# Tile 2 projected among the sampled index scores, row maxima in the last addition, key weights on GpSimd

## The chip, the cores and the metric

The kernel runs on one core of a Trainium2 chip. The core has five engines that run beside each other and wait for each other by semaphores: TensorE (PE, matrix products into PSUM), VectorE (DVE, elementwise work and reductions), ScalarE (ACT, functions and copies), GpSimd (POOL, elementwise work in SBUF) and SyncE (SP, which issues DMAs). The metric is device time in microseconds (us), the median of runs of the whole program.

## The reference

One layer of a decoder for 1024 prompt rows and 64 sampled rows (8 sequences of 8 tokens with 1024 cached positions each). The parts that the change touches, in the words of the reference:

```python
z = jnp.einsum('btd,de->bte', h, w_in)             # h = RMSNorm(x)
u_val, u_gate, q, k, v, qi, ki, wi = jnp.split(z, offs, axis=-1)
k = rope_partial(rms_norm(k.reshape(B, T, N_KV_HEADS, HEAD_DIM), k_norm_g), pos)
...
s = jnp.einsum('bthd,bsd->bths', qi, ki)           # the indexer, 16 heads of 64
score = jnp.einsum('bths,bth->bts', jax.nn.relu(s), wi)
score = jnp.where(causal[None], score, -jnp.inf)
_, sel = lax.top_k(score, topk)                    # 256 keys for each row
```

Behind it stand the attention over the selected keys, a convolution, the output projection and a gated feed-forward network, which take the second half of the time.

## The kernel before

Every engine has its program written out by hand, so that the order on each engine is the order in the code, and waits are on counted semaphores. Rows lie in nine tiles: 0 to 7 of the prompt (128 rows each) and tile 8, the 64 sampled rows (`SAMPLE`). Products of the projections are made of three matmuls (high times high, high times low, low times high; `three`, lines 1170 to 1172).

The stretch that matters runs from 320 to 460 us:

- **The prompt's indexer** ends at about 324 us. For tiles 2 to 7 and each of 16 heads, PE makes scores, ACT rectifies them, and DVE adds them up by weight in two sums, even and odd heads (line 2519). The last addition of a tile joins the two (line 2521).
- **The sampled indexer** (PE from line 1419): for each of the 8 sequences (here called entries 0 to 7) two score matmuls (line 1424), a rectification by ACT (`sample_relu`, line 1938), and a product with the weights (`weigh`, lines 1413 and 1415) that lags by one entry and sums over the entries in three PSUM banks. The semaphore `sw_mm` tells DVE that all eight are summed.
- **The selection** (DVE from line 2549). `bounds` takes for each tile the least of the first 256 scores (line 2556) and the largest of all (line 2557), as ends of an interval. In rounds 0 to 10 the interval is halved: DVE counts the scores of four tiles above the middle (line 2578), ACT those of tiles 4 and 6 in its own order (line 1951, `COUNT_ACT`), and DVE waits for ACT's counts and moves the middle. At round 5 (`JOIN`) the sampled rows join: DVE waits for `sw_mm`, copies their scores from PSUM (line 2532), and takes their bounds. ACT's program has the eight rectifications of the sampled scores between its counts: three ahead of round 0, then one after round 0, two after round 1, one each after rounds 2 and 3 (`SAMPLE_RELUS`).
- **Keys and values** (`project(3, ...)`, PE, behind the sampled indexer): the tile of the sampled rows first, then tiles 0 to 3 together, then 4 to 7. ACT copies the results to `v_tok` and `k_tok` (`take_keys_values`) between its counts. Then the queries (`project(4, ...)`), with the transposes of the keys (line 1232) ahead of tile 7's.
- **The norm of the keys**: when the selection is done, ACT squares all keys (lines 1976 and 1977, semaphore `head_sq`), DVE sums the squares and scales them (lines 2621 and 2626, `head_ms`), GpSimd takes inverse roots (lines 997 and 998, `head_rs`) while DVE makes the masks of the selection (line 2630). Then DVE multiplies the keys by their inverse roots (line 2662) and by the weights `k_norm_g` (line 2668), and rotates them (lines 2678 to 2683, `k_ready`). The queries follow on DVE.

GpSimd's own order is: the splits of weights 17 to 24 (lines 975 and 979), the inverse roots of the keys (`key_inverses`), those of the queries.

The two steps of the selection that the change alters:

```python
dve.tensor_tensor(even, even, odd, ALU.add).then_inc(acc_done, 1)          # L2521
...
dve.tensor_reduce(s_lo[0:r, k:k + 1], work[:, 0:TOPK], AX_X, ALU.min)      # L2556
ins = dve.reduce_max(s_hi[0:r, k:k + 1], work, AX_X)                       # L2557
```

Of the kernel before, what the change touches and what calls it, by code (L numbers as in the profile page):

```python
# [73 lines left out]

CHUNKS = [[], SEL, SEL, ALL, TILES]
BASE = [sum(len(c) for c in CHUNKS[:i]) for i in range(6)]

# [116 lines left out]
def rows_of(t):  # L194
    return SR if t == SAMPLE else P
# [70 lines left out]
def decoder_program(nc, A, O):  # L266

    ctx = ExitStack()
    with ctx:
# [3 lines left out]
        def sem(name):  # L273
            return ctx.enter_context(nc.semaphore(name))
# [208 lines left out]
        head_ms = sem("head_ms")  # L483
        head_rs = sem("head_rs")
        head_sq = sem("head_sq")
        k_ready = sem("k_ready")
# [464 lines left out]
        def _(pool):  # L951
# [31 lines left out]
            def row_rs(j):  # L983
# [5 lines left out]
                if j > 0:  # L989
                    pool.wait_ge(rsbc_mm, j)  # L990
                pool.tensor_tensor(diag[:, :, :], ident.unsqueeze(1).broadcast_to([P, 3, P]),
                                   rs[:, c].unsqueeze(2).broadcast_to([P, 3, P]), ALU.mult).then_inc(diag_ready, 1)

            def key_inverses():
                pool.wait_ge(head_ms, 1)
                m = SAMPLE * NKV
                pool.tensor_tensor(hk[:, 1, 0:m], hk[:, 0, 0:m], half_neg[:, 0:m], ALU.pow)
                pool.tensor_tensor(hk[0:SR, 1, m:], hk[0:SR, 0, m:], half_neg[0:SR, 0:NKV], ALU.pow).then_inc(head_rs, 1)
# [30 lines left out]
            for n in range(17, 25):  # L1029
                split(n)  # L1030
            key_inverses()
            for o in range(LATE_QUERY):
# [129 lines left out]
        def _(pe):  # L1162
# [11 lines left out]
            def last_in_bank(c, t):  # L1174

                if c == 4 and t == SAMPLE:
                    return BASE[4] + TILES.index(4) + 1
                if c < 4 and t == project_bank(c, SAMPLE):
                    return BASE[c] + 1
                b = 4 if t == SAMPLE else t  # L1180
                if b not in CHUNKS[c - 1]:
                    return None
                return BASE[c - 1] + CHUNKS[c - 1].index(b) + 1

            def project(c, n0, width_, evac):


                tiles = CHUNKS[c]
                groups = [tiles[0:1], [t for t in tiles[1:] if t < 4], [t for t in tiles[1:] if t >= 4]]
                if c == 4:  # L1190
                    groups = [[t] for t in tiles]
# [215 lines left out]
            def weigh(b):  # L1407
# [9 lines left out]
                mm.then_inc(sw_mm, 1)  # L1417

            for b in range(NS):
                pe.wait_ge(kis_in[b], 16 * NPG)  # L1420
                if b >= 2:
                    pe.wait_ge(srelu_done, b - 1)
                for j in range(2):
                    mm = pe.matmul(ps[:, 6 * (b % 2) + j, :], qis_t[half_of(b), b, :, :].rearrange("p h t -> p (h t)"),
                                   kis_t[b // 2][half_of(b), j * 512:(j + 1) * 512], start=True, stop=True)
                mm.then_inc(sidx_mm, 1)
                if b > 0:
                    weigh(b - 1)
# [357 lines left out]
        def _(act):  # L1786
# [169 lines left out]
            for i in range(ROUNDS):  # L1956
                if i < HALVINGS:
                    act.wait_ge(sel_mid, i + 1 + (i > JOIN))
                    for k in COUNT_ACT:
                        count(k)  # L1960
                if i >= JOIN:
                    act.wait_ge(sel_mid, i + 2)
                    count(NSEL)
                for b in SAMPLE_RELUS.get(i, ()):
                    sample_relu(b)
                if i == HALVINGS - 3:
                    act.wait_ge(masks_ready, 1)
                    take_keys_values(0)
                if 0 <= i - HALVINGS < 4:
                    take_keys_values(i - HALVINGS + 1)  # L1970
            for o in range(5, NT):
# [356 lines left out]
        def _(dve):  # L2328
# [169 lines left out]
            dve.wait_ge(u_out, 32)  # L2498
            dve.wait_ge(y_out, 16 * EARLY)
            for i in range(NSEL):  # L2500
                t = FIRST + i
# [18 lines left out]
                dve.wait_ge(acc_done, added(i * NI + NI - 1))  # L2520
                dve.tensor_tensor(even, even, odd, ALU.add).then_inc(acc_done, 1)  # L2521
            dve.memset(s_lo[:, :], 0.0)
            dve.memset(s_hi[:, :], 0.0)
            dve.memset(s_cnt[:, :], 0.0)
# [27 lines left out]
            def bounds(cols, first):  # L2552

                for k in range(cols.start, cols.stop):
                    work, place, r = select_tile(k)
                    dve.tensor_reduce(s_lo[0:r, k:k + 1], work[:, 0:TOPK], AX_X, ALU.min)  # L2556
                    ins = dve.reduce_max(s_hi[0:r, k:k + 1], work, AX_X)  # L2557
                link(ins)
# [98 lines left out]
            dve.sem_inc(masks_ready, 1)  # L2657
            dve.wait_ge(head_rs, 1)
            for r, t in parts:
                n = (t.stop - t.start) * NKV  # L2660
                x = k_tok[r, t, :].rearrange("p t (h d) -> p (t h) d", d=HD)
                ins = dve.tensor_tensor(x, x, hk[r, 1, t.start * NKV:t.stop * NKV].unsqueeze(2).broadcast_to(
                    [r.stop, n, HD]), ALU.mult)
            link(ins)
            for r, t in parts:
                n = (t.stop - t.start) * NKV
                x = k_tok[r, t, :].rearrange("p t (h d) -> p (t h) d", d=HD)
                ins = dve.tensor_tensor(x, x, kf[r, K_GK:K_GK + HD].unsqueeze(1).broadcast_to([r.stop, n, HD]), ALU.mult)
            link(ins)
# [617 lines left out]
```

## Time and profile before

| | |
|---|---|
| median of 3 runs | 1554.91 us (1554.4 to 1555.99) |
| the profiled execution | 1559.25 us, its span 1557.2 us |
| busy: PE, DVE | 1455.7 us (93%), 1199.1 us (77%) |
| busy: ACT, POOL | 669.7 us (43%), 790.4 us (51%) |
| mean granted TensorE clock | 0.975 of 2.4 GHz |

A row of a timeline gives the start and the length of an instruction or of several of a kind, in us from the span's start, with the engine, the line, what it writes and reads, and in brackets the idle time of the engine ahead of it and what ended that. PE's matmuls overlap by their pipeline, so the distance between starts tells their price, not the length.

### The profile page before, as it was taken

What the parts mean: (1) busy time and instruction counts of PE and PEld (TensorE: products, weight loads), DVE (VectorE), ACT (ScalarE), POOL (GpSimd) and SP (SyncE); (2) the same over time, 40 slices, a digit from 0 to 9 for tenths busy, and PEclk for the clock granted to TensorE, in tenths of its full rate; (3) what the DMA queues carried; (4) which work ended last, traced back from release to release, by engine and by line L of the source; (5) the groups of instructions that cost most, each with busy time, mean ns of one, the idle gap of its engine ahead of it and who ended that gap; (6) DMA issues with size and microseconds to landing.
All of it is one profiled execution on the core that took longest, in us unless ns stands there. A gap on an engine that the chain in (4) does not pass through costs nothing.

```text
span 1557.2 us, 30539 instructions
## 1 busy us (share of the span) xinstructions
PE 1455.7 (93%) x10161; PEld 1342.1 (86%) x10161; DVE 1199.1 (77%) x2253; ACT 669.7 (43%) x1263; POOL 790.4 (51%) x917
## 2 busy tenths in 40 slices
PE   4999998899986887799998999999999999999999
PEld 4998776637865776689998999999999999999999
DVE  7799979999986876464477777767889777677775
ACT  4200148856445654562144344344344444444442
POOL 4633211050258832026237666667678666776673
PEclk9999989999997999899999999999999999999999
DMA  7312100130154332114113322333322333332222
GB/s 218 89 29 97 54 20 15 28 95 2 56 183 114 116 116 82 33 52 168 55 35 110 108 88 81 95 99 101 99 87 81 117 98 113 101 107 96 81 81 71
DMA packets 97216, 135.01 MB, mean 87 GB/s; under 512 B 15233, under 2 KB 51329, under 8 KB 96991
## 3 DMA queue, kind: packets, MB, share of 16 engines
q1 hardware_dynamic: 95522, 133.00, 26.8%
q8 instruction: 50, 0.82, 0.2%
q10 hardware_dynamic: 1605, 0.87, 0.2%
q14 instruction: 39, 0.32, 0.1%
HBM read 121.17 MB, written 13.02 MB: 86 GB/s over the span
## 4 chain that ended last, share of the span: by engine, by line
PE 50%; POOL 16%; issue 15%; DVE 13%; ACT 4%; DMA 1%; POOLq 0%; DVEq 0%; ACTq 0%
POOL w_lo L1131 14%; PE ps L1170 14%; PE ps L1172 13%; PE ps L1171 13%; DVE mcnt L2578 2%; PE ps L1490 2%; PE ps L1478 2%; ACT rl L1912 1%; PE ps L1462 1%; PE ps L1612 1%; PE ps L1463 1%; DVE y L2457 1%; DVE acc L2519 1%; PE ps L1568 1%; DVE acc L2510 1%
## 5 line engine op out<-in xcount | busy, mean ns | idle before, releaser
L1170 PE MATMUL ps<-hi_t,w_hi 128*128 128x272 f32 (+4 forms) x1672 | 497.3, 297 | 2.9 <-POOL w_lo L1131 2.6
L1171 PE MATMUL ps<-lo_t,w_hi 128*128 128x272 f32 (+4 forms) x1672 | 495.5, 296 | 0.0
L1172 PE MATMUL ps<-hi_t,w_lo 128*128 128x272 f32 (+4 forms) x1672 | 495.2, 296 | 0.0
L1170 PEld LDWEIGHTS ps<-hi_t,w_hi 128*128 128x128 f32 (+1 forms) x1672 | 314.4, 188 | 5.0 <-POOL w_lo L1131 3.0
L1171 PEld LDWEIGHTS ps<-lo_t,w_hi 128*128 128x128 f32 (+1 forms) x1672 | 314.4, 188 | 0.6
L1172 PEld LDWEIGHTS ps<-hi_t,w_lo 128*128 128x128 f32 (+1 forms) x1672 | 314.4, 188 | 0.6
L1131 POOL TENSOR_TENSOR w_lo<-w_raw,w_hi 128x256 fp32r<-128x256 f32 x264 | 200.6, 780 | 152.3 <-ACT w_hi L2188 150.9
L1131 POOL TENSOR_TENSOR w_lo<-raw_up,w_hi 128x256 fp32r<-128x256 f32 x264 | 216.6, 841 | 112.7 <-ACT w_hi L2188 112.5
L1170 PE MATMUL ps<-f_hi,w_hi 128*128 128x272 f32 x704 | 205.6, 292 | 8.1 <-DVE x L3071 7.0
L1172 PE MATMUL ps<-f_hi,w_lo 128*128 128x272 f32 x704 | 203.6, 289 | 0.0
L1171 PE MATMUL ps<-f_lo,w_hi 128*128 128x272 f32 x704 | 203.1, 289 | 0.0
L3071 DVE TENSOR_TENSOR x<-x,ps 128x272 f32<-128x272 f32 x352 | 146.6, 433 | 62.8 <-PE ps L1172 62.8
L1170 PEld LDWEIGHTS ps<-f_hi,w_hi 128*128 128x128 f32 x704 | 133.0, 189 | 11.0 <-DVE x L3071 7.3
L975 POOL CAST w_hi<-w_raw 128x1024 fp32r<-128x1024 f32 x31 | 39.7, 1280 | 184.6 <-PE ps L1172 116.3
L1171 PEld LDWEIGHTS ps<-f_lo,w_hi 128*128 128x128 f32 x704 | 133.1, 189 | 0.0
L1172 PEld LDWEIGHTS ps<-f_hi,w_lo 128*128 128x128 f32 x704 | 132.8, 189 | 0.0
L2457 DVE SCALAR_TENSOR_TENSOR y_e<-u,kf,y_e 128x1024 f32<-128x1024 f32 x83 | 114.6, 1428 | 0.8
L2195 ACT ACTIVATE w_hi<-w_f 128x512 fp32r<-128x512 f32 x88 | 50.4, 620 | 130.8 <-PE ps L1172 128.2
L1131 POOL TENSOR_TENSOR w_lo<-s,w_hi 128x256 fp32r<-128x256 f32 x88 | 101.6, 1183 | 0.0
L1170 PE MATMUL ps<-w_hi,hi_t 128*128 128x512 f32 (+1 forms) x256 | 100.3, 392 | 0.0
L1171 PE MATMUL ps<-w_lo,hi_t 128*128 128x512 f32 (+1 forms) x256 | 99.7, 390 | 0.0
L1172 PE MATMUL ps<-w_hi,lo_t 128*128 128x512 f32 (+1 forms) x256 | 99.7, 390 | 0.0
(363 smaller groups left out, 2820.0 us busy)
## 6 DMA issues: line engine op xcount, KB each, us to landing
raw_up<-in_w_up SPq DMA_DIRECT2D x88, 256.0 KB, 3.0
w_raw<-in_w_gate SPq DMA_DIRECT2D x88, 256.0 KB, 2.6
w_f<-in_w_down SPq DMA_DIRECT2D x88, 256.0 KB, 2.7
w_raw<-in_w_in SPq DMA_DIRECT2D x16, 512.0 KB, 3.6
kt_b<-in_cache_kt SPq DMA_DIRECT2D x48, 128.0 KB, 2.4
v_b<-in_cache_v SPq DMA_DIRECT2D x48, 128.0 KB, 2.4
x<-in_x_t SPq DMA_DIRECT2D x8, 544.0 KB, 7.5
w_raw<-in_w_u SPq DMA_DIRECT2D x8, 512.0 KB, 3.7
```

Of the source, the lines that this page charges most:

```text
L975: pool.tensor_copy(w_hi[:, n % SLOTS, 0:w], w_raw[:, n % RAW, 0:w]).then_inc(split_hi, 1)
L1131: ins = pool.tensor_tensor(lo[:, c], src[:, c], hi[:, c].bitcast(F32), ALU.subtract)
L1170: pe.matmul(out, a_hi, b_hi, start=first, stop=False)
L1171: pe.matmul(out, a_hi, b_lo, start=False, stop=False)
L1172: return pe.matmul(out, a_lo, b_hi, start=False, stop=last)
L1462: pe.matmul(out, q_st[:, i % 2, 0, kh, j, :], k_st[:, 2 * pair + kh, a:a + w], start=True, stop=False)
L1478: mm = pe.transpose(ps[:, 4 + s // 4, (s % 4) * P:(s % 4 + 1) * P], sm[n % 3][:, s * P:(s + 1) * P], ident)
L1490: mm = pe.matmul(ps[:, 6, h * HD:(h + 1) * HD], pt[n % 2][:, s * P:(s + 1) * P], v_tok[:, s, (h // 2) * HD:(h // 2 + 1) * HD], start=(s == ...
L2195: act.activation(hi, down_raw(d % 2), ACT.Copy).then_inc(split_hi, 1)
L2457: dve.scalar_tensor_tensor(yp, up, w, yp, ALU.mult, ALU.add).then_inc(tap_done, 1)
L2578: ins = dve.tensor_scalar(count_place(k), work, s_mid[0:r, k:k + 1], None, ALU.is_lt, ALU.add, accum_out=s_cnt[0:r, k:k + 1])
L3071: dve.tensor_tensor(x1[:, m, c], x1[:, m, c], ps[:, DOWN_BANK[q], 0:BLK], ALU.add).then_inc(x1_added, 1)
```

## The change

It has three parts. The line numbers of the new kernel stand some 10 to 30 higher.

1. The key and value projection of tile 2 (`AHEAD`) is taken out of the group of tiles 0 to 3 and made in slices within the sampled indexer, from entry 2 on, between the score matmuls of an entry and the weighing of the one before. Tile 2 becomes the first of `CHUNKS[3]`, and ACT takes its results together with those of the sampled rows in round 8.
2. The last addition of a tile's scores is a `tensor_tensor_reduce`, which writes the row maximum to `s_hi` as well. `bounds` keeps its maximum for the sampled rows alone.
3. The multiplication of the keys by `k_norm_g` goes from DVE to GpSimd, tile by tile and ahead of the inverse roots. DVE's multiplication by the inverse roots waits for it too.

```diff
-CHUNKS = [[], SEL, SEL, ALL, TILES]
+AHEAD = 2
+CHUNKS = [[], SEL, SEL, [AHEAD] + [t for t in ALL if t != AHEAD], TILES]
...
+            def key_gain():
+
+                pool.wait_ge(head_sq, 1)
+                for t in range(NT):
+                    r = rows_of(t)
+                    x = k_tok[0:r, t, :].rearrange("p (h d) -> p h d", d=HD)
+                    ins = pool.tensor_tensor(x, x, kf[0:r, K_GK:K_GK + HD].unsqueeze(1).broadcast_to([r, NKV, HD]), ALU.mult)
+                ins.then_inc(key_gains, 1)
+
...
             for n in range(17, 25):
                 split(n)
+            key_gain()
             key_inverses()
...
+                if c == 3:
+                    groups = [[SAMPLE], [t for t in tiles if t < 4 and t != AHEAD], [t for t in tiles if 4 <= t < SAMPLE]]
...
+            def project_ahead(first, last):
+
+                for k in range(first, last):
+                    n = N_KV + k // 2
+                    if k % 2 == 0:
+                        pe.wait_ge(split_lo, n + 1)
+                    mm = three(ps[:, AHEAD, 0:512], hi_t[:, k, cols_of(AHEAD)], lo_t[:, k, cols_of(AHEAD)],
+                               *unit(n, k % 2, 512), k == 0, k == KT - 1)
+                if last == KT:
+                    mm.then_inc(proj_done, 1)
+
...
                 mm.then_inc(sidx_mm, 1)
+                if b > 1:
+                    project_ahead(KT * (b - 2) // (NS - 2), KT * (b - 1) // (NS - 2))
                 if b > 0:
                     weigh(b - 1)
...
                     take_keys_values(0)
-                if 0 <= i - HALVINGS < 4:
-                    take_keys_values(i - HALVINGS + 1)
+                    take_keys_values(1)
+                if 0 <= i - HALVINGS < 3:
+                    take_keys_values(i - HALVINGS + 2)
...
-                dve.tensor_tensor(even, even, odd, ALU.add).then_inc(acc_done, 1)
-            dve.memset(s_lo[:, :], 0.0)
-            dve.memset(s_hi[:, :], 0.0)
+                dve.tensor_tensor_reduce(even, even, odd, 1.0, -3.0e38, ALU.add, ALU.max, s_hi[:, i:i + 1]).then_inc(acc_done, 1)
...
-                    dve.tensor_reduce(s_lo[0:r, k:k + 1], work[:, 0:TOPK], AX_X, ALU.min)
-                    ins = dve.reduce_max(s_hi[0:r, k:k + 1], work, AX_X)
+                    ins = dve.tensor_reduce(s_lo[0:r, k:k + 1], work[:, 0:TOPK], AX_X, ALU.min)
+                    if k == NSEL:
+                        ins = dve.reduce_max(s_hi[0:r, k:k + 1], work, AX_X)
...
             dve.wait_ge(head_rs, 1)
+            dve.wait_ge(key_gains, 1)
...
-            for r, t in parts:
-                n = (t.stop - t.start) * NKV
-                x = k_tok[r, t, :].rearrange("p t (h d) -> p (t h) d", d=HD)
-                ins = dve.tensor_tensor(x, x, kf[r, K_GK:K_GK + HD].unsqueeze(1).broadcast_to([r.stop, n, HD]), ALU.mult)
-            link(ins)
```

On PE, at entry 2 of the sampled indexer, before (`kis_t` are cached index keys, `rl` rectified scores, `w_all` the weights of the heads):

```order
1370 L1424 MATMUL ps<-kis_t_70,qis_t 128x512 [waits srelu_done,kis_in2]
1371 L1424 MATMUL ps<-kis_t_70,qis_t 128x512
1372 L1413 MATMUL ps<-rl,w_all 64x512 [waits srelu_done]
1373 L1413 MATMUL ps<-rl,w_all 64x512
1374 L1415 MATMUL ps<-rl_new,w_all 64x8
```

Now a slice of tile 2 (`hi_t` and `lo_t` are the rows, `w_hi` and `w_lo` the weights) stands between the scores and the weighing:

```order
1370 L1449 MATMUL ps<-kis_t_70,qis_t 128x512 [waits srelu_done,kis_in2]
1371 L1449 MATMUL ps<-kis_t_70,qis_t 128x512
1372 L1182 MATMUL ps<-w_hi,hi_t 128x512 [waits split_lo]
1373 L1183 MATMUL ps<-w_lo,hi_t 128x512
1374 L1184 MATMUL ps<-w_hi,lo_t 128x512
1375 L1427 MATMUL ps<-rl,w_all 64x512 [waits srelu_done]
1376 L1427 MATMUL ps<-rl,w_all 64x512
1377 L1429 MATMUL ps<-rl_new,w_all 64x8
```

Entries 2 to 7 get 1, 1, 2, 1, 1 and 2 of the eight slices; the waits of the weighing stay as they were.

On GpSimd, between the last split of the weights and the inverse roots of the keys (`hk`), before:

```order
71 L979 TENSOR_TENSOR w_lo<-w_raw,w_hi 128x256 [waits split_hi]
72 L979 TENSOR_TENSOR w_lo<-w_raw,w_hi 128x256 x3
73 L997 TENSOR_TENSOR hk<-hk,half_neg 128x32 [waits head_ms]
74 L998 TENSOR_TENSOR hk<-hk,half_neg 64x4
75 L1004 TENSOR_TENSOR hk<-hk,half_neg 128x8 [waits head_ms]
```

and now, with the nine multiplications of `k_tok` by the weights in `kf`:

```order
72 L981 TENSOR_TENSOR w_lo<-w_raw,w_hi 128x256 x3
73 L1002 TENSOR_TENSOR k_tok<-k_tok,kf 128x256 [waits head_sq]
74 L1002 TENSOR_TENSOR k_tok<-k_tok,kf 128x256 x7
75 L1002 TENSOR_TENSOR k_tok<-k_tok,kf 64x256
76 L1008 TENSOR_TENSOR hk<-hk,half_neg 128x32 [waits head_ms]
77 L1009 TENSOR_TENSOR hk<-hk,half_neg 64x4
```

The nine wait for the squares, the roots behind them for the sums, and all is in one order.

## Rows read from the trace of the kernel before

**Rows 1.** Timeline of PE: start us, us, engine, line, out<-in, [idle before].

```profile
321.71 1.06 PE L1402 MATMUL ps<-kin_t,qis_t 64*128 64x8 f32 x16 [2.58 <-ACT qis_t L1925]
...
330.38 1.98 PE L1424 MATMUL ps<-kis_t,qis_t 64*128 64x512 f32 x4
...
334.22 1.98 PE L1424 MATMUL ps<-kis_t,qis_t 64*128 64x512 f32 x4
...
355.13 0.23 PE L1415 MATMUL ps<-rl_new,w_all 128*64 128x8 f32 x2
355.29 0.45 PE L1170 MATMUL ps<-w_hi,hi_t 128*64 128x512 f32 x1
355.57 0.40 PE L1171 MATMUL ps<-w_lo,hi_t 128*64 128x512 f32 x1
...
360.86 0.40 PE L1170 MATMUL ps<-w_hi,hi_t 128*128 128x512 f32 x1
```

**Rows 2.** Timeline from the end of the keys on, DVE and PE.

```profile
441.64 0.31 DVE L2690 TENSOR_TENSOR kf<-kf 128x144 f32<-128x144 f32 x1
...
442.48 1.91 PE L1232 MATMUL ps<-kf,k_tok 128*128 128x128 f32 x16
...
459.86 0.43 PE L1462 MATMUL ps<-hi_t,lo_t 128*128 128x128 f32 x1 [3.22 <-DVE lo_t L2766]
```

**Rows 3.** Chain of waits, 396 to 480 us: start us, us, what.

```profile
422.46 2.62 DVE hk L2621 x2
...
425.43 5.58 POOL hk L997
...
431.97 2.63 DVE k_tok L2662 x2
...
434.62 2.63 DVE k_tok L2668 x2
```

**Rows 4.** Timeline of DVE, the bounds and the copy of the sampled scores.

```profile
324.38 0.42 DVE L2556 TENSOR_REDUCE s_lo<-acc 128x1 f32<-128x256 f32 x1
...
331.23 0.17 DVE L2560 TENSOR_TENSOR s_up<-s_hi,s_lo 128x6 f32<-128x6 f32 x1
...
359.15 1.21 DVE L2532 COPY sacc<-ps 64x1024 f32<-64x1024 f32 x1
```

**Rows 5.** Timeline of ACT: rectifications (line 1938) and counts (line 1951).

```profile
332.40 1.03 ACT L1938 ACTIVATE rl<-ps 128x1024 f32<-128x1024 f32 x1 [4.74 <-PE ps L1424]
...
343.92 1.02 ACT L1938 ACTIVATE rl<-ps 128x1024 f32<-128x1024 f32 x1 [2.02 <-PE ps L1424]
346.05 0.83 ACT L1951 ACTIVATE mcnt<-acc,s_mid 128x640 bf16<-128x640 f32 x1 [1.10 <-DVE s_mid L2595]
```

**Rows 6.** Lines 2750 and 2521: xcount, ns min/median/max, first and last start, forms.

```profile
L2750 DVE CUSTOM_DVE_ANT_0 sm<-ps,mneg,hk x64: 335/811/1284, 460.5 to 687.4; 128x128 f32<-128x128 f32 x8, 128x256 f32<-128x256 f32 x8, 128x384 f32<-128x384 f32 x8, 128x512 f32<-128x512 f32 x8
L2750 DVE DVE_READ_ACCUMULATOR2_ANT stat<- x64: 74/83/86, 460.8 to 688.6; 128x1 f32 x64
...
L2521 DVE TENSOR_TENSOR acc<-acc,qi_tok x6: 557/890/1224, 236.6 to 323.0; 128x384 f32<-128x384 f32 x1, 128x512 f32<-128x512 f32 x1, 128x640 f32<-128x640 f32 x1, 128x768 f32<-128x768 f32 x1
```

**Rows 7.** Timeline of POOL, the first split beside the bounds.

```profile
325.37 2.78 POOL L979 TENSOR_TENSOR w_lo<-w_raw,w_hi 128x256 fp32r<-128x256 f32 x4
```

**Rows 8.** POOL's groups by shape: xcount, busy us, mean ns, idle before.

```profile
L1131 POOL TENSOR_TENSOR w_lo<-raw_up,w_hi 128x256 fp32r<-128x256 f32 x264 | 216.6, 841 | 112.7 <-ACT w_hi L2188 112.5
...
L1131 POOL TENSOR_TENSOR w_lo<-s,w_hi 128x256 fp32r<-128x256 f32 x88 | 101.6, 1183 | 0.0
...
L1026 POOL TENSOR_TENSOR qs_tok<-qi_tok,qs_tok 128x1024 fp32r<-128x1024 f32 x6 | 15.4, 2572 | 76.4 <-ACT qs_tok L1860 76.4
```

**Rows 9.** Timeline of DVE, first instruction of tiles 3 and 4.

```profile
237.06 0.41 DVE L2510 TENSOR_SCALAR acc<-rl,wi_tok 128x384 f32<-128x384 f32 x1
...
251.26 2.60 DVE L2510 TENSOR_SCALAR acc<-rl,wi_tok 128x512 f32<-128x512 f32 x1
```

**Rows 10.** A stretch: length, busy PE, PEld, DVE, ACT, POOL, granted clock, DMA.

```profile
325.00:330.00 5.00, 3.94 (x6) 0.98 (x5) 5.00 (x11) 1.94 (x2) 4.84 (x8) 0.50 0.20 43
```

More of the change, by code:

```diff
@@ L484, in decoder_program @@
         head_rs = sem("head_rs")
+        key_gains = sem("key_gains")
         head_sq = sem("head_sq")
@@ L1178, in last_in_bank @@
                 if c < 4 and t == project_bank(c, SAMPLE):
-                    return BASE[c] + 1
+                    return BASE[c] + CHUNKS[c].index(SAMPLE) + 1
                 b = 4 if t == SAMPLE else t
@@ L2499, in _ @@
             dve.wait_ge(y_out, 16 * EARLY)
+            dve.memset(s_lo[:, :], 0.0)
+            link(dve.memset(s_hi[:, :], 0.0))
             for i in range(NSEL):
```

## The prediction

> **What bounds the kernel now.** I read the timelines of PE, DVE and ACT between 320 and 460 us, where all three parts of the change lie, then the chain of waits from 396 us on, and last the groups of GpSimd's instructions by shape, for prices.
>
> In the sampled indexer PE has no gap. Entry 2 begins at 330.38, entry 3 at 334.22: one entry takes 3.84 us, its two score matmuls (four records) and the weighing of the entry before it, end to end; six such periods lead to the last weighing, whose short matmul begins at 355.13, and at 355.29 the projection of keys and values follows [rows 1]. From there PE projects without a pause up to the key transposes at 442.48, which show no idle time ahead of them. The keys are ready at 441.64, when DVE goes on to line 2690 [rows 2]. So PE and DVE reach that point within 1 us of each other, and neither has much to give.
>
> After it DVE sets the end: the first attention score of PE waits 3.22 us for DVE's line 2766 [rows 2]. Ahead of it the chain of waits is DVE's selection, then its sums of the keys' squares (422.46), GpSimd's inverse roots (425.43, 5.58 us), DVE's two key multiplications (431.97 and 434.62, 2.63 us each) and the rotation of the keys [rows 3]. What moves DVE at 441.64 moves the end.
>
> **Part 1, the projection of tile 2.** No work is saved: 24 matmuls of 128x512 leave the projection of part 3 and come back as eight slices of three between the score matmuls and the weighings of entries 2 to 7. The same 24 for the sample rows run from 355.29 to 360.86 [rows 1]: 5.57 us, 0.23 each, of which 0.28 - 0.23 = 0.05 us is the first one's, after another kind of matmul (355.29 to 355.57). Six pieces instead of one block: 5.57 + 5 x 0.05 = 5.8 us. There is no gap to put them into, so the last weighing, which ends at 355.13 + 0.23 = 355.36 now, ends at 361.2.
>
> Who waits for that is DVE, which copies the sampled scores in round 5 of the selection. It does so at 359.15, without a wait [rows 4], 3.8 us after PE is done. This cover is smaller than the 5.8 us: DVE then copies at 361.2, **2.0 us later than now, however early it arrives.** Bounds: 1.6 us if the pieces cost no switch, 2.4 us if each also costs a switch on the way back. PE has its 5.5 us back in the projection, and comes to the key transposes 0.3 us later than now by this part.
>
> **Part 2, the row maxima.** Six reductions leave DVE. The first minimum starts at 324.38, and the difference of the bounds follows at 331.23 [rows 4]: 6.85 us for twelve reductions. Six minima of 0.42 us, overlapping a little, need some 2.1 us: 4.7 us less. Two things take this. The first is the copy of the sampled scores, above. The second is ACT, which runs the counts of tiles 4 and 6 and the rectifications of the sampled scores in one order. Its third rectification ends a wait for PE at 332.40 and stands ahead of the counts of round 0, so these can't start before 333.3, as now. The rectification that ends its wait for PE at 343.92 stands ahead of the counts of round 2, at 346.05 [rows 5]; four of the eight slices are put ahead of its matmul, 4 x 0.7 = 2.8 us, so it runs from 346.7 to 347.7, and those counts start 1.6 us later than now though DVE has saved 4.7 us. The rectifications of entries 6 and 7 hold rounds 3 and 4 in the same way. DVE comes to round 5 at about 360 us, and waits another 1 us for PE. So the 4.7 us are worth **nothing**.
>
> The maximum rides on the last addition as a custom instruction in place of a plain one. The nearest rows: the masked score of attention, the same kind, takes up to 1284 ns at 128x1024, the plain addition up to 1224 [rows 6]. 0.06 us each, six times: **0.36 us**; 0 if it is hidden, 0.84 us if the accumulator read of 83 ns adds to each. PE and DVE both stand behind it.
>
> **Part 3, the key weights.** DVE loses one multiplication, **-2.65 us** (431.97 to 434.62) [rows 3]. GpSimd gets nine, in its order ahead of the inverse roots. They may start with the squares, at 422.46 when DVE's sums start too; the roots start at 425.43 now, so 3.0 us of the nine are covered by DVE's sums and scaling. Their price: GpSimd's subtractions of 128x256 take 2.78 / 4 = 0.695 us in the indexer [rows 7], nine of them 6.3 us; the same shape later takes 841 ns and, at one tile, 1183 ns on average [rows 8], nine 7.6 and 10.6 us. I take 7.3 us, nearer to the lower rows, since the first four run beside a DVE reduction. The roots then start 7.3 - 3.0 = **4.3 us later**, and DVE has nothing else to do: its queue behind the wait for them is the key multiplication, the rotation, and all of the queries. Net of the multiplication: +1.65 us, from +0.65 (6.3 us) to +4.95 (10.6 us).
>
> That DVE and GpSimd hinder each other is seen at the start of two tiles of the prompt's indexer: DVE's multiplication by a scalar takes 0.41 us at 128x384, and 2.60 us at 128x512 [rows 9], where GpSimd's subtraction of a query tile, 2572 ns on average [rows 8], falls on it. The Trainium skill has a rule for this (SBUF — State Buffer, section "Who interferes with whom"): DVE and GpSimd share a pair of ports, and whoever issues first holds it for the whole instruction while the other is blocked. The trace agrees at these rows. By the rule DVE's mask instructions, which are of this kind, and GpSimd's nine would block each other; rival B has a price for that.
>
> **The sum.** 2.0 (scores) + 0.36 (additions) + 1.65 (keys) = **+4.0 us** at the point where the keys are ready, and on from there, since DVE is the one waited for. The profiled execution took 1559.25 us (span 1557.2), 0.28% over the median, so 1563.3 in its terms, and **1554.91 + 4.0 = 1558.9 us** against the median. The bounds add up to +2.2 (1.6 + 0 + 0.65) and +8.2 (2.4 + 0.84 + 4.95): 1557.1 to 1563.1.
>
> **Rivals.**
> *A, the projection is free after all.* The ends of matmuls are modelled, so that PE's fullness in the indexer could hide slack. If PE absorbed 4 us or more of the 5.8, the scores would be there when DVE comes. Round 0 would still be held by ACT, so that DVE came to round 5 some 2 us earlier than now rather than 4.7. Sum: -2.0 + 0.36 + 1.65 = 0.0, with the cheap GpSimd row -1.0: 1553.9 to 1554.9, not slower. Against it: entries of equal length, whatever ACT does.
> *B, the nine cost in full.* Each takes as long as the slowest row of its shape: 10.6 us, +4.95 for the keys, with 2.4 and 0.84 for the rest: 1563.1. For it: the masks are made just then. Against it: four of the nine run beside a reduction, and a reduction took its 0.42 us beside GpSimd's splits [rows 4, 7].
> *C, PE's clock.* PE gets a gap of 445.6 - 443.1 = 2.5 us ahead of the key transposes. Ahead of line 1402 it sat idle 2.58 us [rows 1], and from 325 to 330 the granted clock was 0.50, 1.2 GHz [rows 10]. If that follows here, the 24 matmuls of tile 7 take 5.5 us more; PE has some 3 us to spare before its first score (the 3.22 us above), so 2.5 us come on top: 1561.4. I count it with the forecast.
> *D, a gain.* If DVE's 4.7 and 2.65 us came through, with GpSimd and the scores covered: 1547.6. Each of the waits above speaks against it.
>
> **How the numbers follow.** A measurement of this kernel can tell about 0.2%, 3.1 us. The forecast with C has 0.75: most of it lies over +3.1 us (0.55), the cheap ends of its terms under (0.20). A has 0.11, within. B has 0.07, slower. D has 0.07, faster. So slower 0.62, same 0.31, faster 0.07. The range leaves out D, and a tail above, of B and of the dear ends with C: 1554.3 to 1562.5.
>
> **What would show it.** In the profile after: 24 matmuls of the projection between 330 and 361 us, and entries of 4.5 to 5.2 us instead of 3.84; the copy of the sampled scores about 2 us later than now, released by PE; nine GpSimd rows on the keys of 0.7 to 1.2 us, and DVE idle some 4 us ahead of the key multiplication that is left, released by the inverse roots; PE idle ahead of the key transposes. The prediction is wrong if the copy comes no later than 359.15, if GpSimd needs under 5.6 us for its nine (then part 3 saves), or if the delay at the keys is made up before the first score.

## The result and the profile after

The change makes the kernel slower, as predicted, but by about twice as much: +8.5 us instead of +4.0, and above the range.

| | before | after |
|---|---|---|
| median | 1555.41 us (4 runs) | 1563.89 us (4 runs) |
| ratio, 95% interval | | 1.0051, 1.0038 to 1.0063 |
| the same kernel timed again, 10 runs against 27 | 1556.62 us | 1562.12 us, ratio 1.0044, 1.0030 to 1.0057 |
| profiled execution, span | 1559.25, 1557.2 us | 1562.71, 1560.9 us |

Lines move by 10 to 30: the projection's matmuls are L1182 to L1184 now, the sampled indexer L1427 to L1449, DVE's copy of the sampled scores L2560, GpSimd's key multiplications L1002.

**PE in the sampled indexer**, timeline of the changed kernel (start us, us, engine, line, out<-in), beside [rows 1]:

```profile
330.44 1.98 PE L1449 MATMUL ps<-kis_t,qis_t 64*128 64x512 f32 x4
332.35 0.50 PE L1182 MATMUL ps<-w_hi,hi_t 128*128 128x512 f32 x1
332.69 0.39 PE L1183 MATMUL ps<-w_lo,hi_t 128*128 128x512 f32 x1
332.92 0.40 PE L1184 MATMUL ps<-w_hi,lo_t 128*128 128x512 f32 x1
333.24 1.93 PE L1427 MATMUL ps<-rl,w_all 128*64 128x512 f32 x4
...
335.17 1.98 PE L1449 MATMUL ps<-kis_t,qis_t 64*128 64x512 f32 x4
...
339.90 1.98 PE L1449 MATMUL ps<-kis_t,qis_t 64*128 64x512 f32 x4
...
345.33 0.69 PE L1449 MATMUL ps<-kis_t,qis_t 64*128 64x512 f32 x1
...
361.90 0.23 PE L1429 MATMUL ps<-rl_new,w_all 128*64 128x8 f32 x2
```

An entry with one slice takes 335.17 - 330.44 = 4.73 us, one with two 345.33 - 339.90 = 5.43 us, instead of 3.84. A slice thus costs 0.89 us, two together 1.59. Within a piece the matmuls follow at 0.23 us. The rest is at its two ends: the first one takes 332.69 - 332.35 = 0.34 us, 0.11 more, and the last 333.24 - 332.92 = 0.32 us, 0.09 more. Six pieces, four with one slice and two with two: 4 x 0.89 + 2 x 1.59 = 6.74 us. The last weighing comes at 361.90 instead of 355.13.

**DVE at the bounds and the copy**, timeline, beside [rows 4, 6]:

```profile
323.07 1.22 DVE L2551 CUSTOM_DVE_ANT_0 acc<-acc,qi_tok 128x1024 f32<-128x1024 f32 x1
...
324.47 2.05 DVE L2584 TENSOR_REDUCE s_lo<-acc 128x1 f32<-128x256 f32 x6
...
362.17 1.22 DVE L2560 COPY sacc<-ps 64x1024 f32<-64x1024 f32 x1 [1.48 <-PE ps L1429]
```

The custom addition takes no longer than the plain one, and the prompt's indexer ends 0.11 us later than before, which is less than that end moves from one execution to another (up to 1.1 us, below the table of the experiments). Six reductions are left, 2.05 us. The copy is 3.02 us later, released by PE.

**ACT**, timeline, beside [rows 5]:

```profile
332.46 1.02 ACT L1965 ACTIVATE rl<-ps 128x1024 f32<-128x1024 f32 x1 [4.88 <-PE ps L1449]
333.38 0.82 ACT L1978 ACTIVATE mcnt<-acc,s_mid 128x640 bf16<-128x640 f32 x1
...
347.35 1.02 ACT L1965 ACTIVATE rl<-ps 128x1024 f32<-128x1024 f32 x1 [4.40 <-PE ps L1449]
348.27 0.82 ACT L1978 ACTIVATE mcnt<-acc,s_mid 128x640 bf16<-128x640 f32 x1
```

ACT's counts of round 0 begin at 333.38, as before, since the third rectification stands ahead of them. Those of round 2 come 2.2 us later than before.

**At the keys**: GpSimd's and DVE's timelines, and the instructions of line 1002 (count, ns min/median/max, first and last start):

```profile
424.85 9.65 POOL L1002 TENSOR_TENSOR k_tok<-k_tok,kf 128x256 f32<-128x256 f32 x9 [25.75 <-ACT hsq_k L2005]
434.46 5.43 POOL L1008 TENSOR_TENSOR hk<-hk,half_neg 128x32 f32<-128x32 f32 x1
```

```profile
424.81 2.60 DVE L2650 TENSOR_REDUCE hk<-hsq_k 128x32 f32<-128x2048 f32 x2 [1.45 <-ACT hsq_k L2005]
...
428.32 3.05 DVE L2659 TENSOR_SCALAR mneg<-acc,s_thr 128x384 bf16<-128x384 f32 x6
431.29 1.23 DVE L2659 TENSOR_SCALAR smneg<-sacc,s_thr 64x1032 bf16<-64x1032 f32 x1
...
440.90 2.62 DVE L2692 TENSOR_TENSOR k_tok<-k_tok,hk 128x2048 f32<-128x2048 f32 x2 [6.04 <-POOL hk L1009]
...
447.92 0.31 DVE L2715 TENSOR_TENSOR kf<-kf 128x144 f32<-128x144 f32 x1
```

```profile
428.34 3.63 POOL L1002 TENSOR_TENSOR k_tok<-k_tok,kf 128x256 f32<-128x256 f32 x1
```

```profile
L1002 POOL TENSOR_TENSOR k_tok<-k_tok,kf x9: 726/736/3629, 424.9 to 433.8; 128x256 f32<-128x256 f32 x8, 64x256 f32<-64x256 f32 x1
```

The sums of the squares begin 2.35 us later than before [rows 3]. The nine take 9.65 us. Their median is 0.74 us; one takes 3.63 us, the one that is issued at 428.34 and stands there while DVE's six masks run. The roots begin at 434.46 instead of 425.43 [rows 3], and the keys are ready at 447.92 instead of 441.64 [rows 2]: 6.28 us later.

**PE from the keys on**, timeline, then stretches (length, busy PE, PEld, DVE, ACT, POOL, granted clock, DMA share, GB/s):

```profile
448.03 3.65 PE L1246 MATMUL ps<-kf,k_tok 128*128 128x128 f32 x16 [4.04 <-DVE k_tok L2708]
...
466.14 0.30 PE L1489 MATMUL ps<-hi_t,lo_t 128*128 128x128 f32 x1 [1.77 <-DVE lo_t L2791]
```

```profile
446.60:453.20 6.60, 5.17 (x21) 4.82 (x22) 6.29 (x36) 1.46 (x2) 3.52 (x3) 0.50 0.66 214
453.40:466.90 13.50, 11.60 (x54) 7.74 (x53) 12.46 (x34) 6.93 (x13) 10.60 (x13) 1.00 0.68 235
467.10:501.00 33.90, 21.75 (x99) 15.41 (x99) 19.39 (x57) 14.48 (x46) 24.22 (x47) 0.50 0.59 184
```

PE sits idle 4.04 us ahead of the key transposes (2.5 were expected), and its clock is at 0.50, 1.2 GHz, from 446.5 to 453.3, where before it was at full speed. It still waits 1.77 us for DVE at the first score, which begins at 466.14 instead of 459.86 [rows 2]: 6.28 us later, as the keys.

### The profile page after: what moved, and what is told of

The parts are those of the page before. It is cut to its first block, busy times and chain, and to the rows that moved or that the text cites. A ratio compares the mean times of both kernels' runs of the same rounds, so it can differ in the third digit from the quotient of the medians.

```text
span 1560.9 us, 30548 instructions
## 1 busy us (share of the span) xinstructions
PE 1456.8 (93%) x10161; PEld 1339.2 (86%) x10161; DVE 1191.2 (76%) x2251; ACT 669.6 (43%) x1263; POOL 803.3 (51%) x926
## 4 chain that ended last, share of the span: by engine, by line
PE 53%; POOL 16%; issue 15%; DVE 10%; ACT 4%; DMA 1%; POOLq 0%; DVEq 0%; ACTq 0%; SPq 0%
PE ps L1182 14%; POOL w_lo L1143 14%; PE ps L1183 14%; PE ps L1184 14%; PE ps L1517 2%; PE ps L1505 2%; DVE mcnt L2607 1%; PE ps L1427 1%; PE ps L1449 1%; ACT rl L1939 1%; PE ps L1489 1%; DVE y L2485 1%; PE ps L1595 1%; PE ps L1490 1%; POOL k_tok L1002 1%
## 5 line engine op out<-in xcount | busy, mean ns | idle before, releaser
L1182 PE MATMUL ps<-hi_t,w_hi 128*128 128x272 f32 (+4 forms) x1672 | 497.1, 297 | 3.1 <-POOL w_lo L1143 2.6
L1184 PE MATMUL ps<-hi_t,w_lo 128*128 128x272 f32 (+4 forms) x1672 | 495.2, 296 | 0.0
L1182 PEld LDWEIGHTS ps<-hi_t,w_hi 128*128 128x128 f32 (+1 forms) x1672 | 314.5, 188 | 5.2 <-POOL w_lo L1143 3.0
L1184 PEld LDWEIGHTS ps<-hi_t,w_lo 128*128 128x128 f32 (+1 forms) x1672 | 314.4, 188 | 0.6
L1182 PE MATMUL ps<-f_hi,w_hi 128*128 128x272 f32 x704 | 206.0, 293 | 8.1 <-DVE x L3096 7.1
L1184 PE MATMUL ps<-f_hi,w_lo 128*128 128x272 f32 x704 | 202.7, 288 | 0.0
L1182 PEld LDWEIGHTS ps<-f_hi,w_hi 128*128 128x128 f32 x704 | 133.0, 189 | 11.5 <-DVE x L3096 7.5
L1184 PEld LDWEIGHTS ps<-f_hi,w_lo 128*128 128x128 f32 x704 | 132.8, 189 | 0.0
L1182 PE MATMUL ps<-w_hi,hi_t 128*128 128x512 f32 (+1 forms) x256 | 101.5, 396 | 0.0
L1184 PE MATMUL ps<-w_hi,lo_t 128*128 128x512 f32 (+1 forms) x256 | 100.0, 391 | 0.0
```

What stands on the lines that cost most here:

```text
L1182: pe.matmul(out, a_hi, b_hi, start=first, stop=False)
L1184: return pe.matmul(out, a_lo, b_hi, start=False, stop=last)
```

## The experiments

A letter p with a number is a part of the change: 1 the projection, 2 the row maxima, 3 the key weights. Ratios are to the kernel before, timed beside each group (1556.57, 1557.22 and 1556.62 us). Places are compared with the profiled execution of before.

| kernel | ratio, 95% interval | copy of scores | squares' sums | keys ready |
|---|---|---|---|---|
| the whole change | 1.0051, 1.0038 to 1.0063 | +3.0 us | +2.3 | +6.3 |
| the same, second execution (after_again) | 1.0044, 1.0030 to 1.0057 | +2.0 | +1.3 | +3.1 |
| p1_only | 1.0028, 1.0011 to 1.0046 | +2.0 | +1.3 | +1.3 |
| p2_only | 1.0002, 0.9984 to 1.0021 | -0.7 | -1.0 | -1.0 |
| no_p1 (2 and 3) | 1.0015, 1.0001 to 1.0030 | -0.4 | -0.9 | +3.0 |
| no_p3 (1 and 2) | 1.0024, 1.0008 to 1.0040 | +4.0 | +3.3 | +3.3 |
| one_block | one run, its time not used | +2.2 | +1.5 | +1.5 |
| split_timed | 1.0025, 1.0014 to 1.0036 | +2.9 | +2.2 | +3.5 |
| four_tiles | 1.0015, 1.0001 to 1.0029 | +3.1 | +2.4 | +1.5 |
| act_order | 0.9999, 0.9979 to 1.0018 | -2.6 | -4.6 | -4.6 |
| best | 0.9999, 0.9977 to 1.0022 | +3.3 | +1.3 | +0.3 |

The copy's place also holds what came ahead of it in that one execution: the prompt's indexer ended 1.0 us earlier in after_again, 0.9 in p1_only, 0.8 in p2_only, 0.6 in no_p1, 0.3 in no_p3, 1.1 in act_order, and 0.3 later in one_block, as the row of its last tile shows; in the others it moved by 0.2 us or less.

### One part at a time

p1_only carries the lines of `project_ahead` and the new order of the tiles, p2_only the custom addition and the shorter `bounds`; no_p1 and no_p3 are the change without those of part 1, or without `key_gain`.

```
p1_only:  + project_ahead(...)   + CHUNKS[3] = [2, 0, 1, 3, ...]
p2_only:  + tensor_tensor_reduce(..., s_hi[:, i:i + 1])   - reduce_max for k < NSEL
no_p1:    the change, without the lines of p1_only
no_p3:    the change, without key_gain; both key multiplications on DVE
```

> The slices of tile 2 alone. Theory 1: PE ends the last weighing at 362.1 instead of 355.4, DVE comes to the copy at 359.2 or later and waits until 362.2: +3.0 us there, and 1557.5 to 1559 us in all. Rival: DVE's arrival is itself held by ACT behind the late rectifications (rounds 2 to 4), so that the copy comes later than 362.2, up to 364, and the time is above 1560.

> The row maxima alone. Theory 1: DVE saves 4.7 us at the bounds, but the counts of round 0 on ACT still start after the third rectification, at 333.4; the copy of the sampled scores comes at about 357, 2 us earlier than before, and the keys are ready 2 us earlier; PE then is the last at the key transposes (442.3), but DVE's queries go on 2 us earlier, and the time is 1553 to 1554.5 us. Rival: PE holds everything from the key transposes on, and the time is that of the kernel before.

> Parts 2 and 3 without part 1: the projection of tile 2 goes back to its group. Theory 1 (two waits, added up: the sampled scores come late because PE has no gap for the slices, and the inverse roots come late because the nine multiplications stand ahead of them): the copy of the sampled scores comes some 2 us earlier than in the kernel before (about 357), since ACT's rectifications and not PE then hold the rounds; the inverse roots still start 6 to 7 us later against the squares than before; net of the multiplication the keys are ready 1 to 2 us later than before, and the time is 1556 to 1558 us. Theory 2 (the loss is made behind the keys, by PE's gap ahead of the key transposes and the clock that follows): the gap is still there, about 3 us, and the time stays near 1562.

> Parts 1 and 2 without part 3: the key weights go back to DVE. Theory 1: the copy of the sampled scores at 362.2 as in the changed kernel (3.0 us late), the inverse roots 3.0 us after the squares as before, the keys ready 2.4 to 3.0 us later than before; the time 1557.5 to 1559. Theory 2: PE's gap ahead of the key transposes shrinks to under 2 us, the clock stays up, and the time is within 1 us of the kernel before.

Part 1 alone costs 0.28%; its copy is 2.0 + 0.9 = 2.9 us later than the indexer's end accounts for:

```profile
361.16 1.22 DVE L2549 COPY sacc<-ps 64x1024 f32<-64x1024 f32 x1 [1.48 <-PE ps L1418]
```

Part 2 alone shows no gain, though its interval leaves room for 2.5 us. I had expected the copy some 2 us earlier in p2_only and in no_p1; measured from the indexer's end it comes 0.1 and 0.2 us later than before. ACT in p2_only, timeline:

```profile
333.19 1.03 ACT L1938 ACTIVATE rl<-ps 128x1024 f32<-128x1024 f32 x1 [5.01 <-PE ps L1424]
334.11 0.82 ACT L1951 ACTIVATE mcnt<-acc,s_mid 128x640 bf16<-128x640 f32 x1
```

and DVE in the same kernel:

```profile
323.54 2.06 DVE L2556 TENSOR_REDUCE s_lo<-acc 128x1 f32<-128x256 f32 x6
...
327.38 0.61 DVE L2579 TENSOR_SCALAR_CACHE_REDUCE mcnt<-acc,s_mid 128x384 bf16<-128x384 f32 x1
```

DVE begins round 0 at 327.38 and ACT its counts at 334.11: ACT had waited 5.01 us for PE ahead of a rectification, with the midpoints long there. The 4.7 us are lost on ACT's queue, with or without part 1. In no_p1 the nine take 9.66 us, one of them 3635 ns, and the keys fall from -0.9 at the squares to +3.0: part 3 costs 3.9 us there as in the whole change. no_p3's copy is 1.4 us later than p1_only's, measured from the indexer's end. Its PE is at half clock for 10.2 us from 320.9, that of p1_only for 6.8 us from 322.9, and its first weighing begins 2.0 us later, measured in the same way; that the clock makes the difference is likely, but no run was made for it.

### One block instead of six pieces

```
-                if b > 1:
-                    project_ahead(KT * (b - 2) // (NS - 2), KT * (b - 1) // (NS - 2))
+                if b == NS - 1:
+                    project_ahead(0, KT)
```

> Part 1 alone, with all eight slices of three matmuls in one block behind the scores of entry 7 instead of six pieces. Theory (each piece pays about 0.2 us for two switches, 0.11 us into the projection's matmuls and 0.09 us out of them, and each matmul 0.23 us): the block takes 24 x 0.23 + 0.2 = 5.7 to 5.8 us, 1.0 us less than the 6.74 us of the six pieces, and the copy of the sampled scores comes 1.9 to 2.0 us later than before, measured from the end of the prompt's indexer, where part 1 in six pieces gave 2.9. Rival (a projection matmul itself is dearer here, some 0.28 us): the block takes 6.7 us, and the copy stays at +2.9.

PE's timeline, and DVE's:

```profile
351.77 0.50 PE L1171 MATMUL ps<-w_hi,hi_t 128*128 128x512 f32 x1
352.11 0.40 PE L1172 MATMUL ps<-w_lo,hi_t 128*128 128x512 f32 x1
...
357.12 0.39 PE L1173 MATMUL ps<-w_hi,lo_t 128*128 128x512 f32 x1
357.44 1.93 PE L1416 MATMUL ps<-rl,w_all 128*64 128x512 f32 x4
```

```profile
361.31 1.22 DVE L2549 COPY sacc<-ps 64x1024 f32<-64x1024 f32 x1 [2.33 <-PE ps L1418]
```

The block takes 357.44 - 351.77 = 5.67 us, with one 0.34 at its start and one 0.32 at its end; the six pieces of the change take 6.74. The copy comes 2.16 us later than before, 1.8 later than the indexer's end (which was 0.33 late) accounts for, where six pieces gave 2.9. So the pieces' ends were what the change paid above the matmuls.

### GpSimd's nine, away from the masks

```
-            key_gain()
+            key_gain(0, 4)
             key_inverses()
+            key_gain(4, NT)
```

> The whole change, with four of GpSimd's nine key multiplications ahead of the inverse roots and five behind them, so that the roots and none of the nine run beside DVE's masks. Theory (GpSimd's multiplication takes 0.70 us, and only DVE's masks hold it up: one of the nine took 3.63 us in the change): every one of the nine takes 0.70 to 0.75 us, the roots end about when they did relative to the sums of squares (9.4 us after these begin), and the five behind them add 3.5 us: DVE's key multiplication comes 12.9 to 13.1 us after the sums of squares begin, instead of 16.1, and the keys 3 us earlier than in the change. Rival (1.07 us each is the price of this shape with a broadcast operand, or one of the nine is slow wherever it stands): the five take 5.4 us or more, and the multiplication comes 15 us or more after the sums begin.

GpSimd's timeline, and the instructions of its line:

```profile
424.96 2.84 POOL L1002 TENSOR_TENSOR k_tok<-k_tok,kf 128x256 f32<-128x256 f32 x4 [25.74 <-ACT hsq_k L2006]
427.98 5.59 POOL L1008 TENSOR_TENSOR hk<-hk,half_neg 128x32 f32<-128x32 f32 x1 [0.19 <-DVE hk L2656]
433.49 1.00 POOL L1009 TENSOR_TENSOR hk<-hk,half_neg 64x4 f32<-64x4 f32 x1
434.47 3.52 POOL L1002 TENSOR_TENSOR k_tok<-k_tok,kf 128x256 f32<-128x256 f32 x5
```

```profile
L1002 POOL TENSOR_TENSOR k_tok<-k_tok,kf x9: 732/738/745, 425.0 to 437.2; 128x256 f32<-128x256 f32 x8, 64x256 f32<-64x256 f32 x1
```

All nine now take 732 to 745 ns, 2.84 + 3.52 = 6.36 us together. DVE's multiplication can begin at 437.99, 13.1 us after the sums of the squares. The keys are 3.8 us later than before in this execution, and 3.5 in the next, instead of 6.3. The 2.9 us above the median in one instruction came from the masks.

### The change again, without that wait, and with four tiles

split_timed is split_gain, timed. In four_tiles GpSimd takes the first four tiles only:

```
-                for t in range(NT):
+                for t in range(4):
...
+            (DVE: k_tok of tiles 4 to 7 and of the sample rows by K_GK, as before)
```

> The changed kernel as it is, timed again beside the two kernels below. Theory (what is lost at the keys, 6.3 us, is lost in the end, and where the clock of TensorE is halved in the attention moves single executions by several us to either side): ratio to before 1.004 to 1.005, about 6 to 8 us. Rival (the attention adds some 2 us of its own on top of the 6.3 us): ratio above 1.005.

> The kernel split_gain (four of GpSimd's key multiplications ahead of the inverse roots, five behind them), timed. Theory: the 2.5 us of GpSimd's wait for the masks are gone, keys 3.8 us later than before instead of 6.3: ratio 0.0016 below the changed kernel's, at 1.002 to 1.0035. Rival (what is won at the keys is lost again in the attention, since PE comes to its first score late by itself): ratio within 0.0005 of the changed kernel's.

> Parts 1 and 2 as in the change, and of part 3 only the four tiles whose weights GpSimd multiplies in the 3.0 us beside DVE's sums of squares; tiles 4 to 7 and the sample rows stay with DVE. Theory: the roots start 3.0 us after the sums of squares, as in the kernel before, DVE's second multiplication takes 1.5 us instead of 2.63, and the keys come 1.2 us later than before (the scores' 2.35 us less 1.1): ratio 1.0005 to 1.001, not to be told from before. Rival (GpSimd's four are hit by the masks too, or part 1 costs more in the end than at the keys): ratio 1.0025 or more.

The ratios are 1.0044, 1.0025 and 1.0015: away from the masks the change costs 0.19% less, 3.0 us, with intervals that overlap. Measured from the indexer's end, the keys of the change come 2.5 us later than split_timed's in its first profiled execution, and 0.5 us later in the second, below. So the traces show what the wait costs where it falls on GpSimd, and not how often it does. In four_tiles the roots follow the sums as in the kernel before and DVE's second multiplication takes 1.55 us, from which the 1.0 us at the keys came. Its ratio lies above the 1.0005 to 1.001 that I expected, and below the rival's 1.0025; its interval holds both.

The second execution of the unchanged change gave more than its time. GpSimd's and DVE's timelines in after_again:

```profile
423.77 7.18 POOL L1002 TENSOR_TENSOR k_tok<-k_tok,kf 128x256 f32<-128x256 f32 x9 [25.74 <-ACT hsq_k L2005]
430.92 5.81 POOL L1008 TENSOR_TENSOR hk<-hk,half_neg 128x32 f32<-128x32 f32 x1
```

```profile
426.62 5.48 DVE L2659 TENSOR_SCALAR mneg<-acc,s_thr 128x384 bf16<-128x384 f32 x6
432.02 0.74 DVE L2659 TENSOR_SCALAR smneg<-sacc,s_thr 64x1032 bf16<-64x1032 f32 x1
```

```profile
L1002 POOL TENSOR_TENSOR k_tok<-k_tok,kf x9: 733/755/1054, 423.8 to 429.9; 128x256 f32<-128x256 f32 x8, 64x256 f32<-64x256 f32 x1
```

Here GpSimd goes through, 7.18 us, and DVE's six masks wait: 5.48 us instead of 3.05. DVE can afford it, since it has nothing to do before the roots. The keys are 3.1 us later than before in this execution, with an indexer that ended 1.0 us earlier: 4.1 us, where the first execution has 6.28 - 0.11 = 6.2. The nine are 2.5 us shorter, and the roots 0.4 us longer (5.81 instead of 5.43). So the same code costs 2.1 us more or less at the keys, by which of the two engines is held up.

### Looking for a faster kernel

act_order is part 2 with another order on ACT; best adds four_tiles' part 3 to it.

```
-            for b in range(3):
+            for b in range(2):
                 sample_relu(b)
-SAMPLE_RELUS = {0: (3,), 1: (4, 5), 2: (6,), 3: (7,)}
+SAMPLE_RELUS = {0: (2,), 1: (3,), 2: (4,), 3: (5,), 4: (6, 7)}
```

> Part 2 alone, and ACT's order changed: two rectifications of the sampled scores ahead of the counts of round 0 instead of three, and one behind the counts of each of the rounds 0 to 3, two behind those of round 4. Theory (the 4.7 us that DVE saves with the row maxima are lost at rectifications that wait for PE and stand ahead of the counts): the counts of round 0 start about 328.3 instead of 333.2, DVE comes to the copy of the sampled scores at about 352 and waits there for PE's last weighing at 355.3: copy at 355.4, 3.7 us earlier than before (measured from the end of the prompt's indexer 3 to 4 us), the keys 3 to 4 us earlier, and the time 1551.2 to 1553 where before is 1555 (ratio 0.9975 to 0.9985). Rival (the order of ACT is not what holds it, PE or DVE's own rounds are): the copy within 1 us of before, ratio 1.000.

> The kernel act_order, and part 3 with four of the nine tiles on GpSimd, those that fit beside DVE's sums of squares; DVE multiplies tiles 4 to 7 and the sample rows by the weights as before. Theory: the four take 2.8 us of the 3.0 us of cover, so the inverse roots start when they did relative to the sums, and DVE's second multiplication falls from 2.63 to about 1.5 us: keys 1.1 us earlier than in act_order, 4 to 5 us earlier than before, time 1550 to 1552 where before is 1555 (ratio 0.997 to 0.998). Rival (GpSimd's four are hit by the masks too, or delay the roots): keys no earlier than in act_order, ratio as act_order or above.

In ACT's and DVE's rows the new order did what it was to do, and the time did not follow. act_order, timelines of ACT, DVE and PE:

```profile
327.61 0.83 ACT L1951 ACTIVATE mcnt<-acc,s_mid 128x640 bf16<-128x640 f32 x1
...
332.96 1.03 ACT L1938 ACTIVATE rl<-ps 128x1024 f32<-128x1024 f32 x1 [3.41 <-PE ps L1424]
```

```profile
356.56 1.22 DVE L2532 COPY sacc<-ps 64x1024 f32<-64x1024 f32 x1 [2.40 <-PE ps L1415]
```

```profile
457.00 0.40 PE L1172 MATMUL ps<-w_hi,lo_t 128*64 128x512 f32 x1
...
457.27 0.30 PE L1462 MATMUL ps<-hi_t,lo_t 128*128 128x128 f32 x1
```

Round 0 is counted at 327.61, DVE comes to the copy 2.40 us before PE has the scores (these come 1.2 us later than expected, after 10.2 us at half clock from 321.1 and a wait of PE for ACT's rectification of 0.50 us at 352.69), and the keys are 4.6 us earlier. But the first score at 457.27 waits for no one any more: PE comes to it from its last projection matmul. It is 2.6 us earlier than before, not 4.6, and PE is the bound in this execution. In best the same is seen at once, in PE's and DVE's timelines and in a stretch (columns as above):

```profile
349.71 2.78 PE L1425 MATMUL ps<-rl,w_all 128*64 128x512 f32 x4 [1.98 <-ACT rl L1950]
```

```profile
362.40 1.22 DVE L2544 COPY sacc<-ps 64x1024 f32<-64x1024 f32 x1 [6.81 <-PE ps L1427]
```

```profile
351.20:361.00 9.80, 9.80 (x16) 3.24 (x15) 4.24 (x14) 5.71 (x10) 0.00 (x0) 0.51 0.00 1
```

PE stands 1.98 us at 349.71 until ACT has made a rectification that the new order puts behind counts, and from 350.7 on it runs at 1.2 GHz for 10 us; DVE then waits 6.81 us for it. So the new order moves part of the wait from ACT to PE. Both profiled executions took longer than the median of their kernel (1560.96 us against 1556.12 in act_order, 1566.55 against 1554.75 in best), so these traces need not be typical. Both ratios are 0.9999, with room for some 3 us either way: neither kernel can be told from before, and none of those tried is a shown gain. Whether an order that keeps PE fed would be one was not tried.

## Why the prediction was right in its sign and wrong in its size

**What bounds the kernel: right.** PE had no gap in the sampled indexer, and what moved DVE at 441.64 moved the first score by the same 6.28 us (in after_again by 3.1 and 3.1 us).

**Part 1: the step that failed is "Six pieces instead of one block: 5.57 + 5 x 0.05 = 5.8 us".** The price of a change of kind was read from one row, where an 8-column matmul of the indexer is followed by the projection (0.05 us). Between two full matmuls each piece pays 0.11 us going in and 0.09 coming out: 6.74 us, above my upper end. The cover of 3.8 us was right: 6.74 - 3.8 = 2.9, and the copy came 3.0 us later, 0.1 of it from the indexer.

**The custom additions: mis-sized.** 0.36 us was taken from the masked scores of attention. The new instruction takes 1.22 us at 128x1024, the old one at most 1224 ns [rows 6], so that nothing is left of this term.

**Part 2 worth nothing: right,** and for the reason given: in p2_only ACT's counts wait behind the third rectification, and in act_order, where they don't, DVE comes to the copy 3.9 us earlier than before, measured from the indexer's end.

**The first half of the sum agreed by offset.** At the squares' sums the change is 2.35 us late, and 2.0 + 0.36 were predicted; that is luck. The copy was 3.0 us late, and 0.7 us of it come back between 388 and 399 us, in the rounds after the halvings, which the prediction did not follow. p1_only gains the same 0.7 there (+2.0 to +1.3).

**Part 3: the second step that failed is "I take 7.3 us, nearer to the lower rows".** In the first profiled execution the nine took 9.65 us, in no_p1 9.66, in after_again 7.18. Net of the removed multiplication the keys lost 6.28 - 2.35 = 3.9 us instead of 1.65, within the bounds; this term is all of the 2.3 us by which the keys missed the forecast there. In after_again it is 3.1 - 1.3 = 1.8 us, near what I had. The price was no mean over dear and cheap instructions: eight cost 0.7 to 0.75 us, and one waits for the masks, or the masks wait. I had the masks in rival B, but priced B with nine slow instructions (10.6 us), and my forecast without them. The Trainium skill states a rule that bears on this (SBUF — State Buffer, section "Who interferes with whom"): the engine that issues first holds the shared ports, and issue order, not the kind of operation, decides who blocks. The order in the two executions agrees: in the one the first mask is issued 0.02 us ahead of a multiplication (428.32 and 428.34), and that multiplication takes 3.63 us; in the other a multiplication is issued 0.07 us ahead of the first mask (426.55 and 426.62), and the masks take 5.48 instead of 3.05 us. The prediction also has from the Trainium skill that the holder keeps the ports for the whole instruction while the other is blocked; there the measurements differ, and they decide: the multiplication waited for six masks and not for one, and in split_gain the roots, 5.59 us long, left the masks at 3.05 us. The rule spoke against this place for the nine, and I let it change only a rival.

**Rival C: its clock came, its price did not.** PE's half clock at 446.5 cost nothing at the first score, which still waited 1.77 us for DVE.

**What stays open.** With the measured terms the change is 6.3 us late at the keys, or 4.1 from the indexer's end where GpSimd goes through. The medians differ by 8.5 us (ratio 1.0051, 7.9 us) and by 5.5 us (ratio 1.0044, 6.8 us); the two intervals reach from 1.0030 to 1.0063, 4.7 to 9.8 us. The profile of after_again has a smaller loss at the keys than its ten runs have in time, so the two failed steps do not account for the whole of the miss, and no run shows where the rest arises. Behind the keys the traces show no loss that the change makes every time: from there to the end of the span it took 1113.0 and 1115.1 us, the kernel before 1115.6, and the eight others that leave ACT's order as it was 1111.6 to 1117.6. What moves there is the clock: the stretch at half clock that begins with the attention lasts 34.1 us in the first execution of the change, and before there are two, of 17.1 and 10.2 us with 6.8 between them, and a third of 10.2 from 538.4. In these two executions the change is 8.4 us late at 500 us and 3.6 late from 560 us on. No run here held the clock fixed, so that part was not settled.

## What to carry to other kernels

Work slid into a full engine in pieces pays for both ends of each piece: price the ends from a row where the same two kinds of matmul of full size meet, or put the work in one block. When two engines that get in each other's way overlap by chance, one instruction can wait for a whole row of the other's: read minimum, median and maximum of the group, not its mean, and place the work where the other engine reduces or is idle. A saving on one engine is worth only what the next one leaves: ACT's queue took all of part 2's 4.7 us, and with that out of the way PE took 2 of the 4.6 us that were left at the keys. A new order on one engine can also starve another: look there for new waits.

## What was not expected of the hardware

- A change between the indexer's and the projection's matmuls costs 0.11 us one way and 0.09 the other, in every piece, whether it begins with a wait for a semaphore (even slices) or not (odd ones, as at 337.08).
- One GpSimd multiplication waits for six DVE instructions one after another (3.63 us), and in another execution of the same program six DVE instructions are stretched by it by 2.4 us. The inverse roots of GpSimd, 5.59 us beside the same masks in split_gain, take 5.43 us without them and leave the masks at 3.05: this long instruction on 32 elements a partition hardly meets them.
- The last addition with a running maximum takes DVE no longer: median 892 ns where the plain one takes 890 [rows 6], with 81 ns behind each for reading the maximum. The indexer's end came 0.11 us later in the one execution and 1.0 us earlier in the other, so that a rest of that size can't be seen there.
